# MoE slots gathered straight from the tokens' rows, and a reordered start, in a two-layer decoder trunk

## The chip, the cores and the metric

The kernel runs on one core of one Trainium2 chip. The metric is the device time of one execution in microseconds. One further execution was taken with the hardware profiler; the rows below are from it.

## The reference, cut to what matters

Two layers of a decoder trunk over 320 tokens of width 1024 (256 of a prompt, 8 samples of 8), all in float32. Each layer computes a modulation from a condition vector, four token mixers side by side, and a mixture of experts:

```python
mod = (silu(c) @ w_ada + b_ada)                  # shift, scale, gate, twice
h = rmsnorm(x, g_norm1) * (1 + scale1) + shift1
x = x + gate1 * token_mixing(h)                  # h @ w_in, four mixers, @ w_out
h = rmsnorm(x, g_norm2) * (1 + scale2) + shift2
x = x + gate2 * hier_moe(h)
# hier_moe: top-1 of 4 expert groups, then top-2 of its 8 experts;
# each of the 32 experts: (silu(xb @ w_gate) * (xb @ w_up)) @ w_down, widths 1024, 512, 1024
```

The change touches the first norm and modulation of layer 0, and `hier_moe` of both layers.

## The kernel before, in words

Features lie on the 128 partitions: `xT` holds x as 8 chunks of 128 features by 320 tokens, `mT` the normalised h. Tokens are also taken in three spans of 128, 128 and 64 (`SPANS`).

All weights come through one queue, SyncE's, in a written order: into a ring of six slots of 2 MiB, eight slots in the MoE, each load in two halves of 1 MiB. A load waits until TensorE has used what was in its slot. The order starts with four blocks of `w_ada` (modulation), two blocks of `w_in` (projection), then `STREAM`, which mixes both.

**The start of layer 0.** TensorE's `mod_rows(n)` multiplies block n, ScalarE's `keep_mod_rows(n)` copies the result, `mod_turn(n)` transposes it. For the norm, ScalarE squares x in 8 chunks, GpSimd adds the 8 chunks, TensorE's `row_sums(0)` sums over the partitions, ScalarE's `row_rsqrt(0)` and DVE's `row_scales` make the scales. After `mod_turn(3)` DVE adds the modulation and the projections begin.

**The MoE.** An expert group of the reference has eight experts; the kernel takes it as a pair of "groups" of four (`GE`), so that a layer has 8 groups in 4 pairs. Each expert has 64 slots (`SLOTS`). In `stage_out` the router's choices give each token its rank in its pair (`ranks`, column e) and with each expert (`ranks`, columns 4 and up), and `htok` keeps h with tokens on partitions.

For a pair, DVE's `members` writes a 0/1 matrix from tokens to 128 members. TensorE's `members` then makes two products with it: a small one of 64 columns, each member's ranks and gates (`of_member`), and six matmuls of 512 columns (three spans, two halves) that collect the members' rows, which ScalarE's `keep_members` copies to `rows`. For a group, DVE's `picks` writes a 0/1 matrix from members to the 4 x 64 slots, and TensorE's `gather` multiplies each of 8 chunks of `rows` by it, 256 columns each. The result is copied to `hsel`, the stationary operand of gate and up.

The order on TensorE within a group is written by hand: `gate(0)`, the sums of the group before, `up(0)`, transposes (and, in an odd group, `members` for the next pair), `gate(1)`, `turn(0)`, a gather for the next group of chunks 0 and 1, `up(1)`, chunks 2 and 3, `down(0)`, `turn(1)`, chunks 4 to 7, `down(1)`. The gather of a layer's group 0 runs in `stage_out`. The two experts of a pair of blocks run as matmuls of 64 stationary columns side by side (L1259). Every f32 matmul stands in the profile as two records.

Of the kernel before, what the change touches and what calls it, by code (L numbers as in the profile page):

```python
# [154 lines left out]
def trunk(nc, x_rows, c_rows, windows, pool_kv, st_gla, st_ssm, pages, w_ada, pars, w_in, w_out, w_side, w_gate, w_up, w_down, consts,  # L155
          y, k_p, k_s, wv_p, wv_s, sv_p, sv_s, gla_o, ssm_o, cv_o):
    with ExitStack() as ctx:
# [154 lines left out]
        class moe:  # L312
# [9 lines left out]
            pick = big[:, 9104:9360]  # L322
            wpick = big[:, 9360:9616]
            hsel = L3(9616, 8, GE * SLOTS)
            rows = big[:, 11664:12688]
            outs = L3(12688, 2, 1024)
            hid = L3(14736, 2, FE)
            sums = big[:, 15760:16784]
# [79 lines left out]
        def row_root(n):  # L408
# [2 lines left out]

        GROUPS = NE // GE
        HALF = GROUPS // 2
        SPARSE = dict(members=3, members_mm=9, members_kept=9, picks=7, gather_mm=21, gathered_kept=14, weighted_picks=8, spread_turned=8,
                      spread_copied=8, gate_act=16, hidden=16, hidden_turned=16, hidden_kept=16, slot_out_copied=16, slot_sum_mm=16,
                      sums_kept=16, back_mm=32, back_added=32, moe_step=5, last_half=1)
        m = {n: ctx.enter_context(nc.semaphore(n)) for n in SPARSE}
# [90 lines left out]
        def _(sp):  # L508
# [90 lines left out]
            for l in range(DEPTH):  # L599
# [2 lines left out]
                        load("w_ada", 0, j, w_ada[0, j])  # L602
                for kind, j in STREAM:
                    if kind == "w_in":
                        load_in(l, j)
                    elif kind == "w_ada":
                        load("w_ada", l, j, w_ada[l, j])
                    elif kind == "window":
                        load_keys(l, j)
                        load_values(l, j)  # L610
                    else:
                        if j == 0:
                            sp.wait_ge(cond_full, 34)
# [34 lines left out]
        def _(pe):  # L648
# [61 lines left out]
            def stage_a(l):  # L710
                if l == 0:
                    pe.wait_ge(cond_full, 34)
                    for n in range(4):
                        mod_rows(n)
                        if n == 1:
                            pe.wait_ge(first_full, 32)
                        if n:
                            mod_turn(n - 1)
                        if n == 1:
                            row_sums(0)  # L720
                    mod_turn(3)
                pe.wait_ge(loads, l * LOADS + LOADS_A)
# [376 lines left out]
            def stage_out(l):  # L1099
# [60 lines left out]
                pe.wait_ge(sem["rows_kept"], 3 * l + 3)  # L1160
                pe.wait_ge(sem["gates_kept"], 2 * l + 1)
                for t, (t0, n) in enumerate(SPANS):
                    i = tr(PS[0:32, 1, t0:t0 + n], moe.gt[0:n, t, :])
                i.then_inc(sem["gates_turned"], 1)
                next_mods(1)
                members(HALF * l, PS[:, 0, 0:64], 5)
                if l == 0:
                    mod_turn(15)
                pe.wait_ge(sem["gates_kept"], 2 * l + 2)
                if l == 0:  # L1170
                    pe.wait_ge(sem["mods_kept"], 2)
                for part in ((0, 1), (2, 3), (4, 5, 6, 7)):
                    gather(GROUPS * l, part)

            def members(E, where, bank):

                pe.wait_ge(m["members"], E + 1)
                for t, (t0, n) in enumerate(SPANS):
                    i = mm(where, moe.member[0:n, t, :], moe.place[0:n, t, 4:68], start=(t == 0), stop=(t == 2))
                i.then_inc(m["members_mm"], 1)  # L1180
                for h in range(2):
                    for t, (t0, n) in enumerate(SPANS):
                        i = mm(PS[:, bank + h, :], moe.member[0:n, t, :], moe.htok[0:n, t, h * 512:(h + 1) * 512], start=(t == 0), stop=(t == 2))  # L1183
                    i.then_inc(m["members_mm"], 1)

            def gather(G, chunks):

                pe.wait_ge(m["members_kept"], 3 * (G // 2) + (3 if chunks[-1] >= 4 else 2))
                pe.wait_ge(m["picks"], G + 1)
                for k in chunks:  # L1190
                    i = mm(PS[:, k // 2, (k % 2) * 256:(k % 2) * 256 + 256], moe.rows[:, k * 128:(k + 1) * 128], moe.pick, start=True, stop=True)  # L1191
                i.then_inc(m["gather_mm"], 1)

            def slot_sums(G):
# [38 lines left out]
            def group(l, g):  # L1233
# [50 lines left out]
                gate(0)  # L1284
                if prev:
                    slot_sums(G - 1)
                up(0)
                if g % 2 == 0:
                    if prev:
                        back(E - 1)  # L1290
                    pe.wait_ge(m["weighted_picks"], G + 1)
                    for pair in range(2):
                        tr(PS[:, 4, pair * 128:(pair + 1) * 128], M.wpick[:, pair * 128:(pair + 1) * 128])
                    for t, (t0, n) in enumerate(SPANS):
                        i = tr(PS[:, 5, t0:t0 + n], M.member[0:n, t, :])
                    i.then_inc(m["spread_turned"], 1)
                else:
                    pe.wait_ge(m["sums_kept"], 2 * G)
                    pe.wait_ge(m["weighted_picks"], G + 1)
                    for pair in range(2):  # L1300
                        i = tr(PS[:, 7, pair * 128:(pair + 1) * 128], M.wpick[:, pair * 128:(pair + 1) * 128])
                    i.then_inc(m["spread_turned"], 1)
                    if more:
                        pe.wait_ge(m["spread_copied"], G + 1)
                        members(E + 1, PS[:, 7, 256:320], 4)
                gate(1)
                if g % 2 == 0 and prev:
                    pe.wait_ge(m["back_added"], 8 * E)
# [6 lines left out]
                    gather(G + 1, (2, 3))  # L1315

                if g % 2 and more:
                    pe.wait_ge(m["members_kept"], 3 * E + 6)
                pe.wait_ge(m["spread_copied"], G + 1)
                down(0)  # L1320
                if more:
# [79 lines left out]
        def _(act):  # L1401
# [46 lines left out]

            def stage_a(l):
                if l == 0:  # L1450
                    for n in range(4):
                        keep_mod_rows(n)
                        if n == 0:
                            act.wait_ge(first_full, 32)
                            for k in range(KT8):
                                square(k)
                        if n == 1:
                            row_rsqrt(0)
                G, D = gla, ssd
                act.wait_ge(loads, l * LOADS + LOADS_A)  # L1460
# [156 lines left out]
            def stage_out(l):  # L1617
# [27 lines left out]
                next_mods(1)  # L1645
                keep_rows(2)
                next_mods(1)
                keep_members(HALF * l, PS[:, 0, 0:64], 5)
                keep_gathered(GROUPS * l)

            def keep_members(E, where, bank):
                act.wait_ge(m["members_mm"], 3 * E + 1)
                copy(moe.of_member, where).then_inc(m["members_kept"], 1)
                for h in range(2):
                    act.wait_ge(m["members_mm"], 3 * E + 2 + h)
                    copy(moe.rows[:, h * 512:(h + 1) * 512], PS[:, bank + h, :]).then_inc(m["members_kept"], 1)

            def keep_gathered(G):
                for half in range(2):
# [4 lines left out]
            def group(l, g):  # L1664
                M, G = moe, GROUPS * l + g
                pairs = 6 * NE * l + 6 * GE * g

                act.wait_ge(used, pairs + 4)
                if G:
                    act.wait_ge(m["hidden"], 2 * G - 1)  # L1670
# [3 lines left out]
                    copy(M.back, PS[:, 5, 0:T])  # L1674
                copy(M.spread.rearrange("p a n -> p (a n)"), PS[:, 7 if g % 2 else 4, 0:256]).then_inc(m["spread_copied"], 1)
                if g % 2 and g < GROUPS - 1:
                    keep_members(HALF * l + g // 2 + 1, PS[:, 7, 256:320], 4)
                act.wait_ge(used, pairs + 12)
                if G:
                    act.wait_ge(m["hidden"], 2 * G)  # L1680
# [74 lines left out]
        def _(dve):  # L1755
# [451 lines left out]
            def stage_out(l):  # L2207
# [61 lines left out]
                for n, t in ((128, slice(0, 2)), (64, slice(2, 3))):  # L2269
                    c(tt(Mo.ranks[0:n, t, :], Mo.ranks[0:n, t, :],  # L2270
                         PS[0:n, 4, 36 * t.start:36 * t.stop].rearrange("p (t n) -> p t n", n=36), A_))
                members(l, 0)
                dve.wait_ge(sem["ranks_mm"], 2 * l + 2)
                c(V.tensor_reduce(Mo.km[:, 0:1], PS[:, 2, 4:36], AX.X, ALU.max))
# [3 lines left out]
                c(tt(Mo.km[:, 0:1], Mo.km[:, 0:1], Mo.km[:, 1:2], ALU.max))  # L2278
                V.tensor_copy(crowded[:, :], Mo.km[:, 0:1]).then_inc(sem["crowd_known"], 1)
                dve.wait_ge(sem["gates_turned"], l + 1)  # L2280
                V.tensor_copy(Mo.gT[0:32, :], PS[0:32, 1, 0:T]).then_inc(sem["gates_kept"], 1)
                picks(l, 0)
                if l == 0:
                    dve.wait_ge(sem["mod_mm"], 3)
                    V.tensor_copy(mods[1][:, 0:16, :], turned_mods(3)).then_inc(sem["mods_kept"], 1)
# [1 line left out]
            def members(l, e):  # L2287
# [3 lines left out]
                    dve.wait_ge(m["spread_turned"], 2 * E - 1)  # L2291
                tt(moe.member, spread(K("iota"), 1, 3), spread(moe.ranks[:, :, e], 2, MEMBERS), ALU.is_equal).then_inc(m["members"], 1)

            def by_slot(t):
                return t.rearrange("p (e s) -> p e s", e=GE)

            def picks(l, g):

                G = GROUPS * l + g
                if G:  # L2300
                    dve.wait_ge(m["gather_mm"], 3 * G)
                dve.wait_ge(m["members_kept"], 3 * (G // 2) + 1)
                tt(by_slot(moe.pick), spread(K("iota")[:, 0:SLOTS], 1, GE), spread(moe.of_member[:, g * GE:g * GE + GE], 2, SLOTS),
                   ALU.is_equal).then_inc(m["picks"], 1)

# [19 lines left out]

            def group(l, g):
                Mo, G, E, more = moe, GROUPS * l + g, HALF * l + g // 2, g < GROUPS - 1
                dve.wait_ge(m["picks"], G + 1)
                if G:
                    dve.wait_ge(m["spread_turned"], G)  # L2330
                tt(by_slot(Mo.wpick), by_slot(Mo.pick), spread(Mo.of_member[:, 32 + g * GE:32 + g * GE + GE], 2, SLOTS),
                   M_).then_inc(m["weighted_picks"], 1)
                dve.wait_ge(m["weighted_picks"], G + 1)
                if g % 2 == 0:
                    picks(l, g + 1)
                elif more:
                    members(l, g // 2 + 1)
# [314 lines left out]
```

## Time and profile before

| | us |
|---|---|
| median of 3 runs | 1674.96 (1673.45 to 1676.61) |
| the profiled execution | 1675.15 |
| its span, first to last instruction | 1673.4 |
| TensorE matmuls busy | 1573.3 (94%) |
| VectorE (DVE) busy | 504.7 (30%) |
| ScalarE (ACT) busy | 352.3 (21%) |
| moved from HBM | 604.04 MB |

The span is what the profile divides into shares; the execution is 1.75 us longer than it. PE is TensorE's matmuls, PEld its weight loads, which run beside them; SPq is SyncE's queue.

### The profile page before, as it was taken

What the parts mean: (1) busy time and instruction counts of PE and PEld (TensorE: products, weight loads), DVE (VectorE), ACT (ScalarE), POOL (GpSimd) and SP (SyncE); (2) the same over time, 40 slices, a digit from 0 to 9 for tenths busy, and PEclk for the clock granted to TensorE, in tenths of its full rate; (3) what the DMA queues carried; (4) which work ended last, traced back from release to release, by engine and by line L of the source; (5) the groups of instructions that cost most, each with busy time, mean ns of one, the idle gap of its engine ahead of it and who ended that gap; (6) DMA issues with size and microseconds to landing.
All of it is one profiled execution on the core that took longest, in us unless ns stands there. A gap on an engine that the chain in (4) does not pass through costs nothing.

```text
span 1673.4 us, 24105 instructions
## 1 busy us (share of the span) xinstructions
PE 1573.3 (94%) x9944; PEld 772.9 (46%) x9944; DVE 504.7 (30%) x1213; ACT 352.3 (21%) x709; POOL 33.6 (2%) x54
## 2 busy tenths in 40 slices
PE   5999898999999999999899998989999999999986
PEld 3676555563333333333257665546433333333322
DVE  2353666650001010011045547765300100100113
ACT  2121254431111111011032114533311011011101
POOL 2000100010000000000000000001000000000000
PEclk9999998999999999999999999999999999999999
DMA  9984699998999999999997558996799999999993
GB/s 388 418 330 160 232 349 380 358 419 362 420 419 420 419 420 419 420 419 421 416 371 289 205 209 304 379 380 248 292 420 419 421 419 420 419 421 419 419 421 153
DMA packets 116264, 611.56 MB, mean 365 GB/s; under 512 B 13361, under 2 KB 15538, under 8 KB 53298
## 3 DMA queue, kind: packets, MB, share of 16 engines
q1 hardware_dynamic: 113442, 597.87, 89.3%
q0 software_dynamic: 2704, 12.03, 1.8%
q8 instruction: 84, 1.38, 0.3%
q14 instruction: 34, 0.28, 0.0%
HBM read 604.04 MB, written 5.81 MB: 364 GB/s over the span
## 4 chain that ended last, share of the span: by engine, by line
PE 75%; DMA 11%; DVE 7%; SPq 3%; ACT 2%; issue 1%; DVEq 0%; POOL 0%; ACTq 0%
PE PS L1259 34%; PE PS L752 10%; DMA big<-in_w_gate 5%; DMA ring<-in_w_down 3%; PE PS L1191 3%; PE PS L653 3%; PE PS L1183 3%; PE PS L1199 3%; SPq L546 2%; PE PS L1119 2%; PE PS L698 2%; PE PS L1223 2%; DVE big L1764 2%; DMA ring<-in_w_ada 2%; PE PS L967 1%
## 5 line engine op out<-in xcount | busy, mean ns | idle before, releaser
L1259 PE MATMUL PS<-ring,big 128*64 128x512 f32 x2304 | 510.9, 595 | 16.3 <-DMA ring<-in_w_down 6.9
L1259 PEld LDWEIGHTS PS<-ring,big 128*64 128x64 f32 x2304 | 162.2, 137 | 335.0 <-issue 334.5
L1409 ACT ACTIVATE big<-PS 128x1024 f32<-128x1024 f32 (+5 forms) x226 | 133.2, 612 | 751.5 <-PE PS L1259 326.0
L752 PE MATMUL PS<-mT,ring 128*128 128x320 f32 x768 | 218.4, 437 | 0.0
L1764 DVE TENSOR_TENSOR big<-big,PS 128x512 f32<-128x512 f32 (+4 forms) x60 | 38.0, 633 | 454.4 <-PE PS L1259 352.6
L1259 PE MATMUL PS<-cst,big 128*64 128x512 f32 x384 | 170.4, 594 | 3.9 <-DMA big<-in_w_gate 3.9
L1259 PE MATMUL PS<-big 128*64 128x512 f32 x384 | 170.3, 595 | 0.0
L752 PEld LDWEIGHTS PS<-mT,ring 128*128 128x128 f32 x768 | 143.0, 191 | 57.7 <-issue 3.1
L1259 PEld LDWEIGHTS PS<-cst,big 128*64 128x64 f32 x384 | 50.5, 136 | 69.3 <-issue 69.2
L2315 DVE COPY big<-PS 128x512 f32<-128x512 f32 x16 | 11.1, 692 | 211.9 <-PE PS L1199 211.9
L1259 PEld LDWEIGHTS PS<-big 128*64 128x64 f32 x384 | 50.9, 137 | 43.5 <-issue 43.5
L698 PE MATMUL PS<-ring,cT 128*32 128x128 f32 x1536 | 51.1, 290 | 19.4 <-DMA ring<-in_w_ada 16.5
L653 PE MATMUL PS<-cst,big 128*128 128x128 f32 (+2 forms) x384 | 66.9, 288 | 0.6 <-DVE big L1764 0.3
L653 PEld LDWEIGHTS PS<-cst,big 128*128 128x128 f32 (+2 forms) x384 | 42.5, 142 | 47.9 <-issue 44.1
L1191 PE MATMUL PS<-big 128*128 128x256 f32 x256 | 64.1, 386 | 0.4 <-issue 0.4
L1405 ACT ACTIVATE big<-PS 128x512 f32<-128x512 f32 x32 | 19.1, 597 | 204.6 <-PE PS L1259 204.6
L698 PEld LDWEIGHTS PS<-ring,cT 128*32 128x32 f32 x1536 | 44.5, 117 | 28.1 <-issue 27.7
L1191 PEld LDWEIGHTS PS<-big 128*128 128x128 f32 x256 | 45.1, 190 | 17.1 <-issue 12.7
L1199 PE MATMUL PS<-big 128*128 128x512 f32 x112 | 51.8, 605 | 0.0
L1183 PE MATMUL PS<-big 128*128 128x512 f32 (+1 forms) x96 | 48.0, 626 | 0.0
L1406 ACT ACTIVATE big<-big 128x576 f32<-128x576 f32 (+1 forms) x48 | 33.1, 689 | 49.5 <-DVE big L2189 36.5
L967 PE MATMUL PS<-ring,big 128*32 128x512 f32 x256 | 33.3, 640 | 9.4 <-DMA ring<-in_pool_kv 9.4
(309 smaller groups left out, 1390.8 us busy)
## 6 DMA issues: line engine op xcount, KB each, us to landing
ring<-in_w_up SPq DMA_DIRECT2D x128, 1024.0 KB, 23.0
ring<-in_w_down SPq DMA_DIRECT2D x92, 1024.0 KB, 26.1
ring<-in_pool_kv SPq DMA_DIRECT2D x256, 256.0 KB, 7.5
ring<-in_w_gate SPq DMA_DIRECT2D x64, 1024.0 KB, 22.8
ring<-in_w_ada SPq DMA_DIRECT2D x48, 1024.0 KB, 14.8
cst<-in_w_gate SPq DMA_DIRECT2D x32, 1024.0 KB, 20.4
big<-in_w_gate SPq DMA_DIRECT2D x32, 1024.0 KB, 22.5
ring<-in_w_in SPq DMA_DIRECT2D x24, 1024.0 KB, 6.0
```

The costliest lines, as they stand in the source:

```text
L546: sp.dma_start(ring3(page_slot(b, x), PAGES // 2)[:, j, :], src).then_inc(pages_full[x], 16)
L653: return nc.tensor.transpose(out, in_, ident[0:in_.shape[0], 0:in_.shape[0]])
L698: i = mm(PS[32 * g:32 * g + 32, bank, 0:128], cT[:, k, :], ring3(s, 8)[:, k, 128 * g:128 * g + 128], start=(k == 0), stop=(k == 7))
L752: i = mm(PS[:, c % 2, 0:T], in_block(j)[:, k, m * 128:(m + 1) * 128], mT[:, k, :], start=(k == 0), stop=(k == 7))
L967: mm(PS[32 * g:32 * g + 32, 1, 0:NC].rearrange("p (j n) -> p j n", j=NU), Q.qC[:, b, c, :], ring3(page_slot(b, g // 2), 8)[:, NU * (g % 2) ...
L1119: i = mm(PS[:, 4 + c % 4, 0:T], ring3(slot, 8)[:, 4 * j + x, mc * 128:(mc + 1) * 128], mT[:, k, :], start=(x == 0), stop=(x == 3))
L1183: i = mm(PS[:, bank + h, :], moe.member[0:n, t, :], moe.htok[0:n, t, h * 512:(h + 1) * 512], start=(t == 0), stop=(t == 2))
L1191: i = mm(PS[:, k // 2, (k % 2) * 256:(k % 2) * 256 + 256], moe.rows[:, k * 128:(k + 1) * 128], moe.pick, start=True, stop=True)
L1199: i = mm(PS[:, 6 + h, :], moe.spread[:, pair, :], moe.outs[:, pair, h * 512:(h + 1) * 512], start=(pair == 0), stop=(pair == 1))
L1259: i = mm(PS[SLOTS * x:SLOTS * x + SLOTS, out_bank + half, :], stationary(k, x), w, start=(k == 0), stop=(k == steps - 1))
L1409: return nc.scalar.activation(out, in_, ACT.Copy)
L1764: return V.tensor_tensor(out, a, b, op)
```

## The change

Three edits.

The gather. The matrix of picks now leads from tokens to slots (`pick_tokens`, three spans by 256), made by DVE's new `token_picks` from the tokens' ranks, and TensorE's `gather` multiplies `htok` by it: for each of 8 chunks three matmuls of 256 columns, one for each span, where there was one. The product that collected the members' rows, the tile `rows` and ScalarE's two copies of it are gone. `picks` (members to slots) stays, as the weighted picks are made of it. In `stage_out` the small product for the first pair moves behind `gate(0)` of group 0, into PSUM bank 7, and the gather of group 0 stands around `mod_turn(15)`.

The order of loads. SyncE waits for the second block of modulation rows before it issues the first `w_in` block in layer 0.

The norm. ScalarE squares x ahead of the copies of modulation rows, and the row sums and their root come one block later.

```diff
                     if kind == "w_in":
+                        if l == 0 and j == 0:
+                            sp.wait_ge(sem["mod_rows_mm"], 2)
                         load_in(l, j)
...
-                        if n == 1:
+                        if n == 2:
                             row_sums(0)
...
                 next_mods(1)
-                members(HALF * l, PS[:, 0, 0:64], 5)
+                gather(GROUPS * l, (0, 1))
                 if l == 0:
                     mod_turn(15)
+                gather(GROUPS * l, (2, 3))
                 pe.wait_ge(sem["gates_kept"], 2 * l + 2)
                 if l == 0:
                     pe.wait_ge(sem["mods_kept"], 2)
-                for part in ((0, 1), (2, 3), (4, 5, 6, 7)):
-                    gather(GROUPS * l, part)
+                gather(GROUPS * l, (4, 5, 6, 7))
...
-            def members(E, where, bank):
+            def members(E):
                 pe.wait_ge(m["members"], E + 1)
                 for t, (t0, n) in enumerate(SPANS):
-                    i = mm(where, moe.member[0:n, t, :], moe.place[0:n, t, 4:68], start=(t == 0), stop=(t == 2))
+                    i = mm(PS[:, 7, 256:320], moe.member[0:n, t, :], moe.place[0:n, t, 4:68], start=(t == 0), stop=(t == 2))
                 i.then_inc(m["members_mm"], 1)
-                for h in range(2):
-                    for t, (t0, n) in enumerate(SPANS):
-                        i = mm(PS[:, bank + h, :], moe.member[0:n, t, :], moe.htok[0:n, t, h * 512:(h + 1) * 512], start=(t == 0), stop=(t == 2))
-                    i.then_inc(m["members_mm"], 1)
...
+                pe.wait_ge(m["picks"], 2 * G + 1)
                 for k in chunks:
-                    i = mm(PS[:, k // 2, (k % 2) * 256:(k % 2) * 256 + 256], moe.rows[:, k * 128:(k + 1) * 128], moe.pick, start=True, stop=True)
+                    for t, (t0, n) in enumerate(SPANS):
+                        i = mm(PS[:, k // 2, (k % 2) * 256:(k % 2) * 256 + 256], moe.htok[0:n, t, k * 128:(k + 1) * 128], moe.pick_tokens[0:n, t, :],
+                               start=(t == 0), stop=(t == 2))
...
                 gate(0)
                 if prev:
                     slot_sums(G - 1)
+                else:
+                    members(E)
...
                 if l == 0:
+                    act.wait_ge(first_full, 32)
+                    for k in range(KT8):
+                        square(k)
                     for n in range(4):
                         keep_mod_rows(n)
-                        if n == 0:
-                            act.wait_ge(first_full, 32)
-                            for k in range(KT8):
-                                square(k)
-                        if n == 1:
+                        if n == 2:
                             row_rsqrt(0)
...
+            def token_picks(l, g):
+
+                G = GROUPS * l + g
+                if G:
+                    dve.wait_ge(m["gather_mm"], 3 * G)
+                for t in range(3):
+                    i = tt(by_slot(moe.pick_tokens[:, t, :]), spread(K("iota")[:, 0:SLOTS], 1, GE),
+                           spread(moe.ranks[:, t, 4 + g * GE:4 + g * GE + GE], 2, SLOTS), ALU.is_equal)
+                i.then_inc(m["picks"], 1)
...
                 dve.wait_ge(m["weighted_picks"], G + 1)
+                if more:
+                    token_picks(l, g + 1)
                 if g % 2 == 0:
                     picks(l, g + 1)
```

## Rows read from the trace of the kernel before

**Rows 1.** The page: the chain that ended last, shares of the span by engine.
```profile
PE 75%; DMA 11%; DVE 7%; SPq 3%; ACT 2%; issue 1%; DVEq 0%; POOL 0%; ACTq 0%
```
**Rows 2.** Stretches: length, busy PE, PEld, DVE, ACT, POOL; granted clock, DMA share, GB/s.
```profile
438.90:553.60 114.70, 114.09 (x490) 42.59 (x490) 11.43 (x21) 14.79 (x22) 0.00 (x0) 1.00 1.01 419
...
770.00:844.00 74.00, 63.51 (x266) 23.69 (x263) 12.95 (x26) 7.85 (x13) 0.00 (x0) 1.00 1.00 412
```
**Rows 3.** TensorE by shape, 438.86 to 553.59 us: busy, mean ns, idle before.
```profile
L1191 PE MATMUL PS<-big 128*128 128x256 f32 x32 | 8.1, 386 | 0.0
...
L1183 PE MATMUL PS<-big 128*128 128x512 f32 x8 | 4.0, 618 | 0.0
...
L1183 PE MATMUL PS<-big 64*128 64x512 f32 x4 | 2.2, 641 | 0.0
```
**Rows 4.** TensorE's waits for expert weights, whole span: total us, times, longest.
```profile
PE PS L1259 <- DMA ring<-in_w_down: 6.9, 6, 1.4
...
PE PS L1259 <- DMA ring<-in_w_gate: 5.3, 4, 1.3
...
PE PS L1259 <- DMA ring<-in_w_up: 4.1, 4, 1.3
...
PE PS L1259 <- DMA big<-in_w_gate: 3.9, 5, 1.4
```
**Rows 5.** Timeline, layer 1, ahead of group 0: start, us, engine, line, operation.
```profile
1185.59 0.44 DVE L1764 TENSOR_TENSOR big<-big,PS 128x72 f32<-128x72 f32 x2
...
1187.70 0.30 PEld L1183 LDWEIGHTS PS<-big 128*128 128x128 f32 x2
...
1188.24 0.19 PEld L1183 LDWEIGHTS PS<-big 128*128 128x128 f32 x1 [0.24 <-issue]
1188.67 0.19 PEld L1183 LDWEIGHTS PS<-big 128*128 128x128 f32 x1 [0.24 <-issue]
...
1189.62 0.29 PEld L1183 LDWEIGHTS PS<-big 64*128 64x128 f32 x2 [0.76 <-issue]
1190.67 0.30 PEld L1183 LDWEIGHTS PS<-big 128*128 128x128 f32 x2 [0.76 <-issue]
...
1191.21 0.19 PEld L1183 LDWEIGHTS PS<-big 128*128 128x128 f32 x1 [0.24 <-issue]
...
1197.29 0.64 PE L1259 MATMUL PS<-cst,big 128*64 128x512 f32 x1
```
**Rows 6.** Timeline of TensorE, 1189.4 to 1194.1 us: the first gather records.
```profile
1193.64 0.70 PE L1191 MATMUL PS<-big 128*128 128x256 f32 x2
```
**Rows 7.** Timeline, layer 0, ahead of group 0.
```profile
370.05 0.45 DVE L1764 TENSOR_TENSOR big<-big,PS 128x72 f32<-128x72 f32 x2
...
371.10 1.95 PE L698 MATMUL PS<-ring,cT 128*32 128x128 f32 x64
...
373.15 0.92 PE L1179 MATMUL PS<-big 128*128 128x64 f32 x6
...
384.34 0.64 PE L1259 MATMUL PS<-cst,big 128*64 128x512 f32 x1
```
**Rows 8.** DVE by shape, 438.86 to 553.59 us: the picks.
```profile
L1764 DVE TENSOR_TENSOR big<-cst,big 128x256 f32<-128x256 f32 x2 | 0.9, 426 | 10.8 <-issue 9.3 <-ACT big L1409 1.4
```
**Rows 9.** The start: timeline, two pieces of the chain, a transfer issued at 5.66.
```profile
19.46 3.64 PE L698 MATMUL PS<-ring,cT 128*32 128x128 f32 x64 [1.92 <-DMA ring<-in_w_ada]
...
25.23 1.44 PE L670 MATMUL PS<-big,cst 128*128 128x320 f32 x2 [1.72 <-POOL big L2485]
...
33.24 0.31 DVE L1764 TENSOR_TENSOR modT<-PS,par 128x144 f32<-128x144 f32 x1 [3.11 <-PE PS L653]
...
5.17 25.16 DMA ring<-in_w_ada
...
44.58 2.96 issue
...
ring<-in_w_in SPq DMA_DIRECT2D x1, 1024.0 KB, 27.2
```

More of the change, by code:

```diff
@@ L324, in trunk @@
             hsel = L3(9616, 8, GE * SLOTS)
-            rows = big[:, 11664:12688]
+            pick_tokens = L3(11664, 3, GE * SLOTS)
             outs = L3(12688, 2, 1024)
@@ L413, in trunk @@
         HALF = GROUPS // 2
-        SPARSE = dict(members=3, members_mm=9, members_kept=9, picks=7, gather_mm=21, gathered_kept=14, weighted_picks=8, spread_turned=8,
+        SPARSE = dict(members=3, members_mm=4, members_kept=4, picks=15, gather_mm=21, gathered_kept=14, weighted_picks=8, spread_turned=8,
                       spread_copied=8, gate_act=16, hidden=16, hidden_turned=16, hidden_kept=16, slot_out_copied=16, slot_sum_mm=16,
@@ L1162, in stage_out @@
                 for t, (t0, n) in enumerate(SPANS):
-                    i = tr(PS[0:32, 1, t0:t0 + n], moe.gt[0:n, t, :])
+                    i = tr(PS[0:32, 5, t0:t0 + n], moe.gt[0:n, t, :])
                 i.then_inc(sem["gates_turned"], 1)
                 next_mods(1)
-                members(HALF * l, PS[:, 0, 0:64], 5)
+                gather(GROUPS * l, (0, 1))
                 if l == 0:
                     mod_turn(15)
+                gather(GROUPS * l, (2, 3))
                 pe.wait_ge(sem["gates_kept"], 2 * l + 2)
@@ L1171, in stage_out, with gather @@
                     pe.wait_ge(sem["mods_kept"], 2)
-                for part in ((0, 1), (2, 3), (4, 5, 6, 7)):
-                    gather(GROUPS * l, part)
-            def members(E, where, bank):
+                gather(GROUPS * l, (4, 5, 6, 7))
+            def members(E):
                 pe.wait_ge(m["members"], E + 1)
                 for t, (t0, n) in enumerate(SPANS):
-                    i = mm(where, moe.member[0:n, t, :], moe.place[0:n, t, 4:68], start=(t == 0), stop=(t == 2))
+                    i = mm(PS[:, 7, 256:320], moe.member[0:n, t, :], moe.place[0:n, t, 4:68], start=(t == 0), stop=(t == 2))
                 i.then_inc(m["members_mm"], 1)
-                for h in range(2):
+            def gather(G, chunks):
+                pe.wait_ge(m["picks"], 2 * G + 1)
+                for k in chunks:
                     for t, (t0, n) in enumerate(SPANS):
-                        i = mm(PS[:, bank + h, :], moe.member[0:n, t, :], moe.htok[0:n, t, h * 512:(h + 1) * 512], start=(t == 0), stop=(t == 2))
-                    i.then_inc(m["members_mm"], 1)
[L1186 to L1190, printed above, removed]
-                    i = mm(PS[:, k // 2, (k % 2) * 256:(k % 2) * 256 + 256], moe.rows[:, k * 128:(k + 1) * 128], moe.pick, start=True, stop=True)
+                        i = mm(PS[:, k // 2, (k % 2) * 256:(k % 2) * 256 + 256], moe.htok[0:n, t, k * 128:(k + 1) * 128], moe.pick_tokens[0:n, t, :],
+                               start=(t == 0), stop=(t == 2))
                 i.then_inc(m["gather_mm"], 1)
@@ L1304, in group @@
                         pe.wait_ge(m["spread_copied"], G + 1)
-                        members(E + 1, PS[:, 7, 256:320], 4)
+                        members(E + 1)
                 gate(1)
@@ L1317, in group @@
                 if g % 2 and more:
-                    pe.wait_ge(m["members_kept"], 3 * E + 6)
+                    pe.wait_ge(m["members_kept"], E + 2)
                 pe.wait_ge(m["spread_copied"], G + 1)
@@ L1647, in stage_out, with keep_members @@
                 next_mods(1)
-                keep_members(HALF * l, PS[:, 0, 0:64], 5)
                 keep_gathered(GROUPS * l)
[L1651 to L1656, printed above, removed]
+            def keep_members(E):
+                act.wait_ge(m["members_mm"], E + 1)
+                copy(moe.of_member, PS[:, 7, 256:320]).then_inc(m["members_kept"], 1)
             def keep_gathered(G):
@@ L1666, in group @@
                 pairs = 6 * NE * l + 6 * GE * g
+                if g == 0:
+                    keep_members(HALF * l)
                 act.wait_ge(used, pairs + 4)
@@ L1676, in group @@
                 if g % 2 and g < GROUPS - 1:
-                    keep_members(HALF * l + g // 2 + 1, PS[:, 7, 256:320], 4)
+                    keep_members(HALF * l + g // 2 + 1)
                 act.wait_ge(used, pairs + 12)
@@ L2271, in stage_out @@
                          PS[0:n, 4, 36 * t.start:36 * t.stop].rearrange("p (t n) -> p t n", n=36), A_))
+                token_picks(l, 0)
                 members(l, 0)
@@ L2280, in stage_out @@
                 dve.wait_ge(sem["gates_turned"], l + 1)
-                V.tensor_copy(Mo.gT[0:32, :], PS[0:32, 1, 0:T]).then_inc(sem["gates_kept"], 1)
-                picks(l, 0)
+                V.tensor_copy(Mo.gT[0:32, :], PS[0:32, 5, 0:T]).then_inc(sem["gates_kept"], 1)
                 if l == 0:
@@ L2297, in picks @@
             def picks(l, g):
[L2299 to L2302, printed above, removed]
+                dve.wait_ge(m["members_kept"], HALF * l + g // 2 + 1)
                 tt(by_slot(moe.pick), spread(K("iota")[:, 0:SLOTS], 1, GE), spread(moe.of_member[:, g * GE:g * GE + GE], 2, SLOTS),
@@ L2327, in group @@
                 Mo, G, E, more = moe, GROUPS * l + g, HALF * l + g // 2, g < GROUPS - 1
-                dve.wait_ge(m["picks"], G + 1)
+                if g == 0:
+                    picks(l, 0)
+                dve.wait_ge(m["picks"], 2 * G + 2)
                 if G:
```

## The prediction

> **What bounds the kernel now.** I read the chain of waits first. TensorE is 75% of it, DMA 11% [rows 1], so I asked where TensorE is busy and where it waits. The two MoE stages (about 384 to 844 us and 1197 to 1658 us) are where the change sits 16 times, so the stretches of the span came next. In the middle of layer 0's MoE, two expert groups take 114.7 us and TensorE is busy for 114.09 of them; the DMA share is 1.01 at the same time [rows 2]. Both are full. The reader should see which of them is in front: two groups read 24 weight blocks of 2 MiB, 50.3 MB, which at the 419 GB/s of that row take 120.1 us, while TensorE passes them in 114.7. TensorE is the faster by 5.4 us per two groups and eats the lead with which the ring of eight blocks began. Only in the last two groups of a layer is the lead gone: there TensorE waits for blocks, 20.2 us in 19 waits over both layers (6.9 + 5.3 + 4.1 + 3.9) [rows 4], and the row of 770 to 844 us shows the idle time [rows 2]. So extra TensorE work in a group is paid at once, except for 20.2 us that first fill these waits. DVE is busy for 11.4 of 114.7 us [rows 2] and bounds nothing.
>
> **Part 1: the gather.** Removed, for each pair of groups: six matmuls that gather 128 members' rows, of 128x512. Each f32 matmul is two records, so 12 records of L1183, 8 of them with a stationary of 128 rows and 4 with 64 (the last 64 tokens) [rows 3]; they start at 1187.70 and the next work starts at 1193.64, so 5.94 us, twice in stage_out and six times inside the groups [rows 5, 6]. Also two copies of 128x512 on ScalarE.
> Added, for each group: the gather did 8 matmuls of 256 columns (16 records), now it does 24 (48 records), 8 sets of three stationaries of 128, 128 and 64 rows. What does a set of six records cost? Today's 16 records take 1193.64 to 1197.29, 3.65 us or 0.228 each [rows 5, 6]; a set at that price is 1.37. But no 64-row stationary is among them. The nearest rows that have one are the removed L1183: a set of the same six stationaries at 512 columns took 1187.70 to 1190.67, 2.97 us, and the second set 1190.67 to 1193.64 the same [rows 5]. Undisturbed weight loads are 0.43 apart (1188.24 to 1188.67), so six would be 2.58; the set pays 0.4 us more. The 64-row load starts 0.95 after 1188.67, which is two records and 0.1; the two half-height records fill 1189.62 to 1190.67, 0.525 each; the first 128-row record behind them lasts from 1190.67 to 1191.21, 0.54 [rows 5]. So four of six records are 0.1 us longer: the weight load around a change of height is not hidden. At 256 columns the same shows once: behind the last 64-row record, the second gather record ends the first at 1193.64 + 0.70 - 0.386 = 1193.95, so 0.32 instead of 0.228 [rows 3, 6]. I take four at 0.32 and two at 0.228: 1.74 us a set, 13.9 a group, 10.24 more than 3.65. The bounds: none exposed, 1.37 a set and 7.3 more a group; all six exposed, 1.92 a set and 11.7 more.
> The Trainium skill, TensorEngine Tiling (Array Packing), Key Properties, lists 64x128 as a tiling mode of its own and says that changing the mode drains the engine. By that rule, which speaks against this change, a set pays for two changes; it has no price, and the trace agrees with it in the 0.1 us steps above.
>
> **Inside the groups, per layer.** Groups 1 to 7 are gathered inside the MoE: 7 x 10.24 = +71.7. Three member gathers go: 3 x 5.94 = -17.8. The small member matmul of the first pair moves from stage_out behind gate(0): +0.92 [rows 7]. Sum +54.8 for each layer. The pace becomes 114.7 + 2 x 10.24 - 5.94 = 129.2 us for two groups, behind the DMA's 120.1, so the ring stays full and the 20.2 us of waits go: -10.1 a layer. Net +44.7 a layer, +89.4 in all. Covered, and so costed at nothing: token_picks is three DVE operations of 128x256 at 0.426 us [rows 8], 1.3 us a group, queued behind weighted_picks and ahead of picks, members and the sums' additions; they are issued a group ahead of the gather that needs them, on an engine with 100 us free in 115. Without that cover each group would pay 1.3 us, 18 in all. The first pair's of_member copy, picks and weighted picks (about 1 us) lie under up(0), 16 matmuls of 512 columns.
>
> **In stage_out, ahead of group 0.** Layer 1: ranks end at 1185.59 + 0.44 = 1186.03; three token picks take 1.28 and some 0.2 for gaps and hand-over, so the gather starts at 1187.5 and ends 13.9 later at 1201.4, where group 0 began at 1197.29 [rows 5]: +4.1. Layer 0: ranks end at 370.50, but TensorE is busy with a modulation block until 371.10 + 1.95 = 373.05; then 13.9 us of gather and one transpose of about 0.4 give 387.3 where the group began at 384.34 [rows 7]: +3.0. The wait for mods_kept sits after half the gather, so its DVE copy is in time. Together +7.1. The count of members, and with it the branch, comes 1.3 us later on DVE, still ahead of the gather's end.
>
> **Part 2: the start.** SyncE now waits for the second modulation block (ending 19.46 + 3.64 = 23.10) before it issues the first two projection blocks; queued behind that wait are modulation blocks 4 and 5 [rows 9]. Loads land in the order of issue: the fourth modulation block at 5.17 + 25.16 = 30.33, the first projection block, issued at 5.66, 27.2 us later at 32.9 [rows 9]. At 23.1 some 7 us of transfers still lie in the queue, so it doesn't run dry and the order is the one it has now. Nothing lands sooner or later; were there a gap, TensorE would pay it one for one, because the chain shows it idle for 2.96 us at 44.58 for modulation block 4 [rows 9]. Squares first takes away TensorE's 1.72 us wait for GpSimd's sum [rows 9], but the block behind it then waits for its load, and the fourth block's landing still rules. The row sums move behind the third block (at most 3.64 us, as the second [rows 9]), so the row scales come up to 3.6 us later; DVE's 3.11 us of idle time ahead of the modulation's addition [rows 9] takes most, and the rest, 0.5, goes into the 2.96 us idle. I cost part 2 at 0, between -1.7 (the wait taken away shows in full) and +0.5 (that cover gone).
>
> **The sum.** 89.4 + 7.1 + 0 = +96.5. The profiled execution took 1675.15 us (span 1673.4), 0.2 above the median of 1674.96: 1771.7, so 1772.
>
> **The rivals.**
> (a) No change of height is paid (1.37 a set). For it: 128-row loads hide well today. Against it: both L1183 sets. Groups +7.3: 7 x 7.3 - 17.8 + 0.9 - 10.1 = +24.1 a layer; stage_out +1.2 and 0: 1725 us. Chance 0.09.
> (b) Every load is exposed (1.92 a set, 11.7 more a group): 7 x 11.7 - 17.8 + 0.9 - 10.1 = +54.9 a layer, stage_out +5.6 and +4.4: 1795 us. For it: short matmuls leave less room to hide a load. Against it: 0.228 in today's gather. The Trainium skill, TensorE: Matmul & The Clock Gate, "What overlaps and what doesn't", says that a weight load overlaps a running matmul only where the row group differs, which is this case; today's 0.228 steps, all on the same rows, disagree. Chance 0.10.
> (c) The lead of the DMA isn't restored and the 20.2 us of waits stay: 1792 us. Against it: 129.2 against 120.1. Chance 0.02.
> (d) The other side: the half-height records run beside their neighbours and cost nothing, a set 4 x 0.228 = 0.91, a group 7.3, 3.65 more. Then two groups need 114.7 + 7.3 - 5.94 = 116.1 us, under the DMA's 120.1, and hide; it decides below a set of 1.14 (where the sum meets 120.1). Group 0 starts 2.5 to 3.6 us earlier: about 1670 us. Against it: 64-row records aren't shorter (641 ns against 618) [rows 3] and are 0.525 apart. Chance 0.03.
>
> **How the numbers follow.** The forecast has 0.76. Its own range is 1764 to 1780 (0.05 us a set are 6 us). A set with two exposed records would give about 1748. The range of 1750 to 1795 takes in the forecast, (c) and (b), and leaves (a) and (d), 0.12, below it. A change of 0.2% (3.3 us; the three runs differ by 3.2) is what can be told from none: slower is 0.96 from the forecast, (a), (b) and (c) with 0.01 taken off, faster 0.02 and same 0.02 from (d) and that 0.01.
>
> **What would show it.** Two groups in mid-layer 129 us (122 for (a), 132 for (b)), DMA share about 0.93 there; 768 gather records with a third of them 64 rows high, their sum some 222 us; no TensorE waits for weight blocks at a layer's end; group 0's gate at about 387 in layer 0; TensorE still idle until about 47.5 us at the start. Wrong would be a pace of 120 us (DMA was the bound) or waits of TensorE on token picks.

## The result: 4.7% slower, and the profile after

The changed kernel takes 1755.62 us (median of 4 runs, 1752.6 to 1756.79); the kernel before, on the same chip, 1675.78. The ratio is 1.0472, 95% interval 1.0454 to 1.0491. The forecast was slower, 1772 us, between 1750 and 1795. The direction and the range held; the growth came out at 79.8 us where 96.5 were forecast, and where the 16.7 us went is told below.

The page of the changed kernel, busy time and the chain (line numbers move: the gather is L1189 now, the experts' matmuls L1258, the sums of the slots L1198):

```profile
PE 1670.5 (95%) x10360; PEld 832.1 (47%) x10360; DVE 520.9 (30%) x1261; ACT 344.2 (20%) x693; POOL 33.6 (2%) x54
...
PE 83%; DVE 6%; DMA 5%; SPq 3%; ACT 2%; issue 1%; DVEq 0%; POOL 0%; ACTq 0%
```

TensorE's share of the chain went from 75% [rows 1] to 83%, the DMA's from 11% to 5%: the end of each layer no longer waits for weights. There is no wait of L1258 for a DMA at all, against the four rows of before [rows 4].

Stretches of the changed kernel (columns as in [rows 2]): one pair of groups in mid-layer, and the last group of layer 0.

```profile
453.80:581.48 127.68, 127.07 (x542) 50.65 (x542) 13.45 (x27) 13.81 (x20) 0.00 (x0) 1.00 0.97 394
...
836.85:881.70 44.85, 44.15 (x186) 14.76 (x187) 8.68 (x16) 5.65 (x8) 0.00 (x0) 1.00 0.70 279
```

Two groups take 127.68 us instead of 114.70 [rows 2]. The transfers now go at TensorE's pace: 394 GB/s over 127.68 us are 50.3 MB, the weights of two groups, where they went at 419 GB/s before [rows 2]. Same stretch, the gather by shape (busy, mean ns):

```profile
L1189 PE MATMUL PS<-big 128*128 128x256 f32 x64 | 17.7, 399 | 0.0
...
L1189 PE MATMUL PS<-big 64*128 64x256 f32 x32 | 11.1, 428 | 0.0
```

96 records for two groups, where there were 32 of L1191 and 12 of L1183 [rows 3].

Where the growth lies is read from six places of the chain in both kernels: the projection that opens `stage_out` (L1119, after L1121), the first expert matmuls (L1259, after L1258) and the last product of the layer (L1231, after L1230). Before:

```profile
333.28 17.51 PE PS L1119 x64
384.41 13.89 PE PS L1259 x63
839.30 4.57 PE PS L1231 x16
1148.82 17.51 PE PS L1119 x64
1197.36 13.89 PE PS L1259 x62
1653.18 4.57 PE PS L1231 x16
```

After:

```profile
335.39 17.51 PE PS L1121 x64
388.80 7.02 PE PS L1258 x28
881.71 4.57 PE PS L1230 x16
1188.28 17.51 PE PS L1121 x64
1240.24 7.02 PE PS L1258 x30
1733.16 4.57 PE PS L1230 x16
```

| stretch | before | after | growth | forecast |
|---|---|---|---|---|
| start to stage_out, layer 0 | 333.28 | 335.39 | +2.1 | 0 |
| stage_out, layer 0 | 51.13 | 53.41 | +2.3 | +3.0 |
| MoE, layer 0 | 454.89 | 492.91 | +38.0 | +44.7 |
| between the MoE of layer 0 and stage_out of layer 1 | 309.52 | 306.57 | -3.0 | 0 |
| stage_out, layer 1 | 48.54 | 51.96 | +3.4 | +4.1 |
| MoE, layer 1 | 455.82 | 492.92 | +37.1 | +44.7 |
| tail, to the span's end | 20.22 | 20.34 | +0.1 | 0 |

The differences add up to 80.1 us, the growth of the span (1673.4 to 1753.5). The two MoE stages carry 14.3 of the 16.4 us by which the spans' sum fell short. The +2.1 and the -3.0 are no work of the gather. Over the twelve profiles of this case the first stretch lies between 333.3 and 336.4 us and the one between the layers between 306.6 and 311.6, with the old and the new gather mixed: e11, which has the old one, takes 306.9 us there, and e10, which has the new one, 311.6.

What a set of six records costs is seen in TensorE's weight loads. Timeline of the changed kernel, layer 1, ahead of group 0:

```profile
1226.67 0.73 PEld L1189 LDWEIGHTS PS<-big 128*128 128x128 f32 x4 [0.53 <-DVE big L1762]
1227.73 0.29 PEld L1189 LDWEIGHTS PS<-big 64*128 64x128 f32 x2 [0.33 <-issue]
1228.36 0.73 PEld L1189 LDWEIGHTS PS<-big 128*128 128x128 f32 x4 [0.33 <-issue]
1229.42 0.29 PEld L1189 LDWEIGHTS PS<-big 64*128 64x128 f32 x2 [0.33 <-issue]
1230.05 0.73 PEld L1189 LDWEIGHTS PS<-big 128*128 128x128 f32 x4 [0.33 <-issue]
```

From 1228.36 to 1230.05 a set is 1.69 us (forecast 1.74): 1.06 for the four records of 128 rows and 0.63 for the two of 64.

### The profile page after: what moved, and what is told of

Same layout as the page of the kernel before. It is cut to its first block, busy times and chain, and to the rows that moved or that the text cites. A ratio compares the mean times of both kernels' runs of the same rounds, so it can differ in the third digit from the quotient of the medians.

```text
span 1753.5 us, 24916 instructions
## 1 busy us (share of the span) xinstructions
PE 1670.5 (95%) x10360; PEld 832.1 (47%) x10360; DVE 520.9 (30%) x1261; ACT 344.2 (20%) x693; POOL 33.6 (2%) x54
## 4 chain that ended last, share of the span: by engine, by line
PE 83%; DVE 6%; DMA 5%; SPq 3%; ACT 2%; issue 1%; DVEq 0%; POOL 0%; ACTq 0%
PE PS L1258 38%; PE PS L1189 12%; PE PS L754 10%; DMA ring<-in_pool_kv 3%; PE PS L1198 3%; PE PS L655 3%; SPq L546 2%; PE PS L700 2%; PE PS L1121 2%; DVE big L1762 2%; PE PS L1222 2%; DMA ring<-in_w_ada 1%; PE PS L1096 1%; PE PS L969 1%; PE PS L1029 1%
## 5 line engine op out<-in xcount | busy, mean ns | idle before, releaser
L1258 PE MATMUL PS<-ring,big 128*64 128x512 f32 x2304 | 508.5, 595 | 0.0
L1258 PEld LDWEIGHTS PS<-ring,big 128*64 128x64 f32 x2304 | 159.8, 137 | 317.1 <-issue 316.4
L1410 ACT ACTIVATE big<-PS 128x1024 f32<-128x1024 f32 (+5 forms) x210 | 125.2, 612 | 855.2 <-PE PS L1258 386.0
L1189 PE MATMUL PS<-big 128*128 128x256 f32 (+1 forms) x768 | 216.0, 409 | 0.4 <-DVE big L1762 0.4
L1258 PE MATMUL PS<-cst,big 128*64 128x512 f32 x384 | 170.0, 594 | 0.0
L1258 PE MATMUL PS<-big 128*64 128x512 f32 x384 | 169.6, 595 | 0.0
L1189 PEld LDWEIGHTS PS<-big 128*128 128x128 f32 (+1 forms) x768 | 124.6, 188 | 88.5 <-issue 81.3
L1762 DVE TENSOR_TENSOR big<-cst,big 128x256 f32<-128x256 f32 (+1 forms) x72 | 27.4, 436 | 244.1 <-PE PS L1189 198.0
L1258 PEld LDWEIGHTS PS<-big 128*64 128x64 f32 x384 | 51.1, 137 | 53.9 <-issue 53.9
L1258 PEld LDWEIGHTS PS<-cst,big 128*64 128x64 f32 x384 | 50.7, 136 | 50.9 <-issue 50.5
L1198 PE MATMUL PS<-big 128*128 128x512 f32 x112 | 51.8, 605 | 0.0
```

Source lines behind the costliest of these rows:

```text
L1198: i = mm(PS[:, 6 + h, :], moe.spread[:, pair, :], moe.outs[:, pair, h * 512:(h + 1) * 512], start=(pair == 0), stop=(pair == 1))
L1258: i = mm(PS[SLOTS * x:SLOTS * x + SLOTS, out_bank + half, :], stationary(k, x), w, start=(k == 0), stop=(k == steps - 1))
L1410: return nc.scalar.activation(out, in_, ACT.Copy)
L1762: return V.tensor_tensor(out, a, b, op)
```

## The experiments

**The third span filled up to 128 rows (e3_full_height).** Is it the height of the third stationary that costs, or the number of them?

```diff
                 c(V.memset(moe.L, 0.0))
+                V.memset(moe.htok[64:128, 2, :], 0.0)
+                c(V.memset(moe.pick_tokens[64:128, 2, :], 0.0))
...
-                for t in range(3):
-                    i = tt(by_slot(moe.pick_tokens[:, t, :]), ...)
+                for t, (_, n) in enumerate(SPANS):
+                    i = tt(by_slot(moe.pick_tokens[0:n, t, :]), ...)
...
-                        i = mm(PS[...], moe.htok[0:n, t, k * 128:(k + 1) * 128], moe.pick_tokens[0:n, t, :],
+                        i = mm(PS[...], moe.htok[0:128, t, k * 128:(k + 1) * 128], moe.pick_tokens[0:128, t, :],
```

> The changed kernel with the third span filled up with zeros to 128 rows, so that all three stationaries of a set have one height; two DVE memsets per layer are added. Theory (a set pays for the two changes of height): a set of six records falls from 1.685 us to 6 x 0.213 = 1.28, a group's gather from about 13.2 to 10.4, two groups from 127.7 to about 122.3, and the time by 2 x (7 x 2.7 + 3) = 44 to about 1712 us. Rival (three stationaries from the tokens' rows cost this much, whatever their height): 1755 us and 127.7 us for two groups.

Measured: 1714.26 us, ratio to the kernel before 1.0225 (1.0192 to 1.0257). The gather's 768 records are busy for 174.7 us instead of 216.0, and the sums of the slots two groups apart stand 122.6 us apart, as expected:

```profile
569.38 3.63 PE PS L1198 x8
...
691.98 3.63 PE PS L1198 x8
```

So 41 of the 80 us are the price of a lower stationary, although the rows that fill it up are zeros and add nothing to the result. The other 39 are the balance of the rest: three matmuls for one, less the member gathers and the waits that went.

**The order turned around in every second chunk (e10_back_and_forth).** What is paid: each 64-row record, or each change of height? Same records, fewer changes.

```diff
                 for k in chunks:
-                    for t, (t0, n) in enumerate(SPANS):
+                    for x, t in enumerate((2, 1, 0) if k % 2 else (0, 1, 2)):
+                        n = SPANS[t][1]
...
-                               start=(t == 0), stop=(t == 2))
+                               start=(x == 0), stop=(x == 2))
```

> The changed kernel with the spans taken in the order 0, 1, 2 for an even chunk and 2, 1, 0 for an odd one: the same 48 records a group, 16 of them 64 rows high, but half as many changes of height. Theory A (each change costs about 0.2 us, a load and a drain): a pair of chunks falls from 3.37 to 2.97 us, a group's gather by 1.6, the time by 2 x (7 x 1.6 + 1.6) = 26 to about 1730 us. Theory B, the prediction's picture (each 64-row record, and the step before and behind it, is 0.1 us longer): a pair falls by 0.2, the time by 13 to about 1742 us. Rival (neither height nor order matters): 1755 us.

Measured: 1739.72 us, ratio to the kernel before 1.0387 (1.0372 to 1.0402). By the time alone this is nearer to theory B's number. The weight loads decide otherwise (layer 1, ahead of group 0):

```profile
1223.79 0.73 PEld L1190 LDWEIGHTS PS<-big 128*128 128x128 f32 x4 [0.53 <-DVE big L1763]
1224.85 0.73 PEld L1190 LDWEIGHTS PS<-big 64*128 64x128 f32 x4 [0.33 <-issue]
1225.91 1.59 PEld L1190 LDWEIGHTS PS<-big 128*128 128x128 f32 x8 [0.33 <-issue]
1227.83 0.73 PEld L1190 LDWEIGHTS PS<-big 64*128 64x128 f32 x4 [0.33 <-issue]
```

A run of four 64-row records takes 1.06 us (1224.85 to 1225.91), exactly as long as four of 128 rows, and a run of eight takes 1.92 (1225.91 to 1227.83). With two taking 0.63 above, every run of n records fits n x 0.215 + 0.20: a record costs the same at either height, and each change of height costs 0.20 us. By theory B four 64-row records would have taken 4 x 0.315 = 1.26. Why then not 1730 us? My expectation counted the changes wrongly: chunks are gathered in parts of two, two and four, which hold 4, 4 and 8 runs of one height in the changed kernel and 3, 3 and 5 here, so a group saves 5 x 0.20 = 1.0 us and not 1.6. For 14 groups and twice 1.4 in `stage_out` (16 runs against 9) that is 16.8 us: 1739, where 1739.72 was measured. The stages of the two profiles agree: each MoE is 6.8 us shorter than in the changed kernel, and `stage_out` 1.3 and 1.4.

**The third span left out (e4_two_spans).** Where does the weight stream take over?

```diff
-                    for t, (t0, n) in enumerate(SPANS):
+                    for t, (t0, n) in enumerate(SPANS[0:2]):
...
-                               start=(t == 0), stop=(t == 2))
+                               start=(t == 0), stop=(t == 1))
```

> The changed kernel without the gather's third span (the 64 last tokens are left out of the slots): 32 records a group, all 128 rows high. Theory (below a pace of 120 us for two groups the weight stream is the bound): TensorE alone would need 127.7 - 2 x 6.1 = 115.5 us for two groups, so it waits for weights again at the end of each layer, and the time is that of the kernel before within some us: 1668 to 1678 us. Rival (TensorE's work alone sets the time): 1755.6 - 2 x (7 x 6.1 + 6.5) = 1657 us, and no waits for weights.

Measured: 1665.53 us, ratio to the kernel before 0.9939 (0.9912 to 0.9967). That is between the two expectations, 2.5 us under the lower end of the first and 8.5 above the second. Two groups take 115.7 us, and waits are back:

```profile
558.70 3.63 PE PS L1198 x8
...
674.39 3.63 PE PS L1198 x8
```

```profile
PE PS L1258 <- DMA ring<-in_w_down: 6.7, 6, 1.3
```

So the weight stream does hold TensorE up again at this pace, but for 6.7 us, less than my theory took. The stream's hand shows in the stage's length: the MoE takes 454.8 us in each layer, as in the kernel before (454.89 and 455.82), though TensorE is busy for 448.95 us of it here and for 442.6 and 442.95 there. What the profile shows of the gain lies ahead of the MoE: group 0 starts 48.65 us behind the opening of `stage_out` in layer 0 instead of 51.13, and 45.58 instead of 48.54 in layer 1. That is 5.4 us, about the lower end of the measured gain. This kernel leaves out a fifth of the tokens.

**Half the bytes of the expert weights, in both kernels (e5_before_half_bytes, e6_after_half_bytes).** Which of the two bounds, TensorE or the stream?

```diff
-                        sp.dma_start(ring3(slot, src.shape[1])[:, ks], src[:, ks]).then_inc(...)
+                        w2 = src.shape[2] // (2 if 3 * GE * it + q >= EXPERT_RING else 1)
+                        sp.dma_start(ring3(slot, src.shape[1])[:, ks, 0:w2], src[:, ks, 0:w2]).then_inc(...)
```

> The kernel before with half the columns of each expert weight block loaded from the ninth block of a layer on (the other half keeps an older block's values). Theory (the 20.2 us of waits at the layers' ends are the weight stream's rate): they go, two groups stay at 114.7 us, and the time is 1675.8 - 20 = 1655 us. Rival (the waits are hand-over between queue and engine, whatever the bytes): 1675 us.

> The changed kernel with the same halved loads. Theory (in the changed kernel TensorE alone sets the MoE's pace): 127.7 us for two groups and 1755 us, no change within 3 us. Rival (the weight stream still holds TensorE up, through waits or through shared memory): faster by more than 5 us.

Measured: the kernel before falls to 1652.61 us, ratio 0.9854 (0.9823 to 0.9886), and has no wait for expert weights left; the changed kernel stays at 1755.88, ratio to the kernel before 1.048 (1.0447 to 1.0514). The pace of two groups, first of the one, then of the other (columns as in [rows 2]):

```profile
556.70:671.42 114.72, 114.11 (x491) 42.62 (x490) 11.41 (x21) 14.79 (x22) 0.00 (x0) 1.00 0.66 220
```

```profile
453.54:581.23 127.69, 127.08 (x543) 50.64 (x542) 13.45 (x27) 13.81 (x20) 0.00 (x0) 1.00 0.60 198
```

With half the traffic neither pace moves by 0.1 us. So mid-layer is TensorE's in both kernels, the transfers don't slow it, and the stream costs the kernel before 23.3 us and the changed kernel nothing. By the stages of the profiles it is 23.7 us: the MoE takes 443.49 and 443.48 us in e5, 11.4 and 12.3 less than in the kernel before.

**The start, put back and taken alone (e1_gather_only, e2_start_only, e7_wait_only, e8_squares_only).** Four kernels take the three small edits apart:

```diff
 # e1: the changed kernel without, e2: the kernel before with all of this;
 # e7: the first edit alone, e8: the other two
+                        if l == 0 and j == 0:
+                            sp.wait_ge(sem["mod_rows_mm"], 2)
...
-                        if n == 1:
+                        if n == 2:
                             row_sums(0)
...
+                    act.wait_ge(first_full, 32)
+                    for k in range(KT8):
+                        square(k)
                     for n in range(4):
                         keep_mod_rows(n)
-                        if n == 0:
-                            act.wait_ge(first_full, 32)
-                            for k in range(KT8):
-                                square(k)
-                        if n == 1:
+                        if n == 2:
                             row_rsqrt(0)
```

> The changed kernel with the start as it was before (no wait of SyncE, squares and row sums in their old places). Theory (the start costs 1.56 us, the delay of the second projection chunk between the two profiles): 1754 us. Rival (the start gives something, or nothing): 1755.6 to 1757 us.

> The kernel before with the change's start alone (SyncE's wait, squares first, row sums one block later). Theory: 1675.8 + 1.5 = 1677.3 us, and the modulation block behind the first projection chunk takes 3.3 us at a granted clock of 0.5, where it took 1.96. Rivals: 1675.8 (that block's slow pass is chance, not the change) or 1674 (the wait for GpSimd taken away shows).

> The kernel before with SyncE's wait alone. Theory (loads land in the order of issue and the queue does not run dry): no change, 1675.8 us within 1. Rival (the wait delays modulation block 4): its landing moves from 47.5 us and the time rises by as much.

> The kernel before with the squares first and the row sums one block later, without SyncE's wait. Theory (TensorE's longer idle time ahead of the third block is what brings the granted clock down): the 1.5 us of the start appear here too, 1677.3 us. Rival (they come with the wait): 1675.8 us.

Measured: e1 1755.19 us (the changed kernel 1755.62 in its own runs); ratios to the kernel before, 1676.4 there: e2 0.9995 (0.9981 to 1.0009), e7 1.0005 (0.9993 to 1.0017), e8 1.0005 (0.9989 to 1.0021). None can be told from no change. The times alone don't exclude my theory of 1.56 us (a ratio of 1.0009): e2's interval ends just there, and those of e7 and e8 reach beyond. The profiles take away its ground, which was the fifth modulation block (`mod_rows(4)`). In the profile of the changed kernel it ran at a granted clock of 0.56, for the most part at the lower of the two levels (1.2 instead of 2.4 GHz), and took 3.32 us; in the profile of e2, whose start is the same, it ran at 1.00 and took 1.95, and in that of e1, whose start is the old one, at 0.60 and 3.09. The rows are of the changed kernel, of e2 and of e1:

```profile
47.48 3.32 PE PS L700 x64
```

```profile
47.30 1.95 PE PS L700 x64
```

```profile
46.75 3.09 PE PS L698 x64
```

Over all twelve profiles it took 1.95 or 1.96 us in five and 2.49 to 3.33 in seven; the old start has both (1.96 in the kernel before, 3.33 in e11), and so has the new one. So nothing ties it to the change.

**The kernel before with its own member gather filled up (e11_members_full_height).** Can the finding make the kernel before faster?

```diff
+                V.memset(moe.htok[64:128, 2, :], 0.0)
+                c(V.memset(moe.member[64:128, 2, :], 0.0))
...
-                    i = mm(where, moe.member[0:n, t, :], moe.place[0:n, t, 4:68], ...)
+                    i = mm(where, moe.member[:, t, :], moe.place[:, t, 4:68], ...)
...
-                tt(moe.member, ...).then_inc(m["members"], 1)
+                tt(moe.member[:, 0:2, :], ...)
+                tt(moe.member[0:64, 2:3, :], ...).then_inc(m["members"], 1)
...
-                        i = mm(PS[...], moe.member[0:n, t, :], moe.htok[0:n, t, h * 512:(h + 1) * 512], ...)
+                        i = mm(PS[...], moe.member[:, t, :], moe.htok[:, t, h * 512:(h + 1) * 512], ...)
```

> The kernel before with the third span of its own member gather filled up with zeros to 128 rows (two memsets and one more DVE operation per pair): 0.8 us less of TensorE for each of eight member gathers. Theory (the weight stream bounds each layer's end, so only the two in stage_out, which let the stream go on earlier, can show): 0 to 2 us faster, 1674 to 1676 us. Rival (TensorE's work sets the time here too): 6.5 us faster, 1669.5 us.

Measured: 1672.86 us, ratio 0.9996 (0.9981 to 1.0012): no change that can be told, and the rival's 6.5 us (a ratio of 0.9961) lie outside the interval. TensorE's 12 records take 5.21 us instead of 5.93:

```profile
1185.08 5.21 PE PS L1183 x12
```

In `stage_out` the saving shows, 1.0 and 1.1 us. Inside the MoE it does not: the stages take 455.0 and 454.83 us, and TensorE's waits for expert weights rise to 23.6 us. Work taken away from TensorE there comes back as waiting for the stream.

No version that computes the whole reference beat the kernel before; the filled-up gather, 1714.26, is the best with the change in it.

## Why the prediction was right in its course and off in its size

**What bounds the kernel.** Right, and shown by the halved bytes: TensorE sets the pace inside a layer, the stream only the ends. So the added TensorE work was paid. (Of the 20.2 us of waits, 0.6 lies a group earlier than the last two of a layer.)

**The gather's term was sized too high; this is the step that failed.** The prediction put 13.9 us on a group's gather, 10.24 more than today's 3.65. Measured, from the chain, the three parts take 3.18, 3.37 and 6.55, in all 13.10, in the groups and 13.56 in `stage_out`; in the kernel before they take 0.87, 1.06 and 1.73, in all 3.66. The changed kernel first, then the kernel before:

```profile
473.92 3.18 PE PS L1189 x12
...
484.12 3.37 PE PS L1189 x12
...
495.09 6.55 PE PS L1189 x24
```

```profile
521.42 0.87 PE PS L1191 x4
...
529.30 1.06 PE PS L1191 x4
...
537.97 1.73 PE PS L1191 x8
```

So the 3.65 taken off was right, and this term's miss lies in the new gather. Two things were wrong in the working. The price of an undisturbed record, 0.228, was today's 16 records divided by 16, and that sum holds one change itself: 16 x 0.215 + 0.20 = 3.64. The record costs 0.215, and a set 1.69 instead of 1.74, 0.4 us a group. The other 0.4 come from the entries: all parts were priced alike, but by the chain the first and the third, which follow transposes with a stationary of 128 x 128, don't pay for their entry. The second follows expert matmuls with stationaries of 64 columns, and pays: 1.06 against 0.87 above, and 2.79 against 2.59 for twelve records of one height in e3:

```profile
530.31 2.59 PE PS L1189 x12
...
539.92 2.79 PE PS L1189 x12
```

So the change from the experts' 64 columns to 128 costs what a change in height costs, about 0.20 us. The growth per group is read from the sums of the slots, before at 497.08 and 553.59, after at 515.53 and 581.48: 65.95 - 56.51 = 9.44 in a group that has no member gather, where 10.24 stood. Over 14 groups that is 11.2 us, two thirds of the miss. The rest of the picture held: the change of height is paid at every set (e3), at 0.1 us for each of four records, which e10 reads more simply as 0.20 us for each of two changes. The Trainium skill, TensorEngine Tiling (Array Packing), Key Properties, says that a change of the tiling mode drains the engine; e10 agrees as far as the price is paid at the changes alone, 0.20 us each. Whether that is a drain or the next weight load (0.19 us), which is not hidden there, no run separates. The Trainium skill, TensorE: Matmul & The Clock Gate, "What overlaps and what doesn't", says that a weight load overlaps a running matmul only where the row group differs. The runs show otherwise: loads on the same 128 rows are hidden at 0.215 us a record, and those that are not hidden stand where the height differs.

**The waits that went** were sized too low, which also made the forecast too high. The rows gave 20.2 us [rows 4]. Without them, in e5, the MoE stages are 23.7 us shorter in all. TensorE's idle time there falls by the 20.2; the other 3.6 lie in its busy time, which for the same matmuls falls from 442.60 and 442.95 to 440.99 and 440.98 us. That is some 0.19 us for each of the 19 waits, which no row of waits holds.

**The member gather** was right: 7 x 9.44 - 17.8 + 0.9 = 49.2 us of added work in a layer, and the changed kernel's MoE stages are 49.4 us longer than those of e5, which have no waits either. **Stage_out** grew by 2.3 and 3.4 for 3.0 and 4.1; in layer 1 the gather is 0.3 us shorter than forecast, and begins 0.3 sooner. **The picks** on DVE cost nothing, as expected: DVE is busy 13.45 of 127.68 us, and no wait of TensorE on them lies inside the groups. **The start** was right at 0 as far as e2 can tell; the fifth modulation block begins at 47.48 us, where it began at 47.54.

**What was luck.** 1755.62 us lies below 1764 to 1780, the range that the prediction gave its own mechanism. It lies inside 1750 to 1795 only because the lower end was drawn wider, near the 1748 us of a set with two exposed records, which is not what happened. Both misses, the gather and the waits, went the same way.

**The rivals.** (a), no price for the height, is excluded by e3, where taking the changes away took 41 us off; (b), every load exposed, by the set of 1.69 and by the runs of eight in e10; (c), the waits stay, by the trace and e6; (d), the other side, by e10, where 64-row records run one after the other at the price of full ones.

**Open.** What the 0.20 us at a change consist of, and why a wait costs more than its row says, was not tried apart. Whether the start costs 1 us or nothing lies within the scatter of the runs.

## What to carry to other kernels

Price a new arrangement of matmuls by its runs of equal height: here a run of n records of 256 columns costs n x 0.215 + 0.20 us, and a stationary that is filled up with zeros was cheaper than one that ends early. An average over a run already holds its entry, so don't add the entry again. Where an engine and the transfers are both full, find which is in front before adding work: here the added work first filled the stream's waits, 11.4 and 12.3 us a layer, and cost its full price only beyond them.

## What the runs showed of the hardware that was not expected

A record costs the same at 64 and at 128 rows, and the price lies in the change alone, 0.20 us. The same 0.20 us stands where the gather follows the expert matmuls with their 64 columns (2.79 against 2.59 us in e3). Halving the bytes of the weight stream (419 to 220 GB/s) left TensorE's pace at 114.7 us for two groups: the transfers don't disturb it. The granted clock behind one idle stretch of 2 to 3 us in the start was at its full level in some executions and at half in others, with the same code up to there: in e2 the 64 records took 1.95 us behind 2.87 us of idle time, in the changed kernel 3.32 behind 2.12.
